# Expert stage of a decoder block: gate-up with one column group for each expert, weights in pieces of the contraction, and discarded TensorE passes ahead of weight waits

### Which function is being tuned?

```python
def expert(acc, inp):
    wg, wu, wd, c = inp
    hid = jax.nn.silu(h @ wg) * (h @ wu)
    return acc + (hid @ wd) * c[..., None].astype(h.dtype), None

out, _ = lax.scan(expert, jnp.zeros_like(h), (w_gate, w_up, w_down, jnp.moveaxis(combine, -1, 0)))
```

### Which lines change?

The four column groups of a gate-up matmul now belong to the four experts of a batch, and all the contraction is accumulated in PSUM. The gate-up weights are stored in four pieces for a batch, each with two of the eight contraction slices for all four experts, of the same 2 MB as an expert's weights before; a piece is released when its own matmuls are done. SwiGLU runs once on a batch (128 x 256) straight from PSUM, two transposes (`HT`) turn its result, and the copies, `fold` matmuls and per-expert tanh steps go. The next batch's gather is cut in two halves, one before and one after those transposes. `stay_busy` is issued ahead of each piece's wait (4 matmuls in a batch's body, 8 in the last batch), and in the last batch ahead of both down halves. The first down half gets an 11th buffer. Two small end jobs change their PSUM bank.

```diff
--- before.py
+++ after.py
...
@@ -120,7 +120,8 @@
 
 
 
-BATCH_C = ["GU0.c", "GU1.c", "T0.c", "GU2.c", "T1.c", "GU3.c", "T2.c", "T3.c", "WT.c"]
+BATCH_C = ["GU.c", "HT.c", "WT.c"]
+PIECES_GU = KT // 2
 GATHER_N, DOWN_C, FINAL_C = ["G0.n", "G1.n"], ["O0.c", "O1.c"], ["NF0.c", "NF1.c"]
 SUMMED = ((0, 0), (1, 0), (0, 1), (1, 1))
 SEG = dict(first=GATHER_N, body=BATCH_C + GATHER_N + DOWN_C, last=FINAL_C + BATCH_C + DOWN_C)
...
@@ -313,7 +314,8 @@
         s_rm, s_ra, s_re = sem("router_maxima"), sem("router_args"), sem("router_exps")
 
         s_gu = [sem(f"gate_up_loaded{i}") for i in range(6)]
-        s_dw = [[sem(f"down_half{h}_loaded{i}") for i in range(n)] for h, n in enumerate((10, 10))]
+        s_dw = [[sem(f"down_half{h}_loaded{i}") for i in range(n)] for h, n in enumerate((11, 10))]
+        s_used = sem("gate_up_pieces_used")
         s_out1 = sem("out1_loaded")
         s_sq, s_xn, s_xr, s_w = sem("squares_summed"), sem("x_normed"), sem("expert_input_done"), sem("selection_weights_ready")
         s_wr = sem("router_weights_scaled")
@@ -383,12 +385,12 @@
 
 
         slots = [ring[:, i * SLOT:(i + 1) * SLOT] for i in range(NSLOT)]
-        GU = [b.rearrange("p (k w f) -> p k w f", k=KT, w=2)
+        GU = [b.rearrange("p (k j n) -> p k j n", k=2, j=BE)
               for b in (pair_a[:, :], slots[0], slots[1], slots[3], slots[2], pair_b[:, :])]
         down_homes = (r_X[:, :], r_qkT[:, :], nsa[:, 4096:6144], r_kpad[:, :], xs[:, :, :].rearrange("p t d -> p (t d)"),
                       x[:, :, :].rearrange("p t d -> p (t d)"), q_and_ya[:, :], attention[:, :], early[:, :])
-        DW = [[b[:, 0:D] for b in down_homes] + [nsa[:, 3072:4096]], [b[:, D:2 * D] for b in down_homes] + [cst[:, C_ROT:C_ROT + D]]]
-        nf = DW[0][3]
+        DW = [[b[:, 0:D] for b in down_homes] + [nsa[:, 3072:4096], m0[:, 1024:2048]], [b[:, D:2 * D] for b in down_homes] + [cst[:, C_ROT:C_ROT + D]]]
+        nf = DW[0][1]
         NGU, NDW = len(GU), [len(homes) for homes in DW]
 
         def loads_before(homes, home, r):
@@ -413,6 +415,12 @@
         def step_out(*at):
             k, n = place(*at)
             return emptied[k], n + 1
+
+        def piece_used(r, b, i):
+
+            if i < PIECES_GU - 1:
+                return s_used, (r * NB + b) * (PIECES_GU - 1) + i + 1
+            return step_full("body", "GU.c", r, b)
 
         def rounds(eng, body):
 
...
@@ -508,12 +516,13 @@
             first_dw(9, (0,))
             sp.wait_ge(s_xr, len(PIECES))
             first_dw(9, (1,))
+            sp.wait_ge(*is_full("route1"))
+            first_dw(10, (0,))
             sp.wait_ge(s_seed, 4)
             first_dw(5)
 
             def reload_gu(e):
-                last = (e - NGU) // BE
-                sp.wait_ge(*step_full("last" if last == NB - 1 else "body", f"GU{(e - NGU) % BE}.c", 0, last))
+                sp.wait_ge(*piece_used(0, (e - NGU) // BE, (e - NGU) % BE))
                 first_gu(e)
 
             def reload_dw(b):
...
@@ -1120,11 +1129,20 @@
                     for i in range(4 * n):
                         mm(o[:, 0:P], ident, ident, True, True)
 
+                def gather_part(n, t, h, o):
+
+                    for k in range(4):
+                        ins = nc.tensor.matmul(o[:, k * P:(k + 1) * P], xe[:, t, (4 * h + k) * P:(4 * h + k + 1) * P],
+                                               selG[:, t, :, :].rearrange("p e s -> p (e s)"), start=t == 0 and k == 0, stop=t == 1,
+                                               skip_group_check=True)
+                    if t == 1:
+                        end(f"G{h}.n", ins)
+
                 def gather(n):
 
                     os = [start(f"G{h}.n") for h in range(2)]
                     for t in range(TT):
-                        if seg == "first" and isinstance(r, int):
+                        if isinstance(r, int):
                             if t == 1:
                                 stay_busy(begin("pos1"), 1)
                                 places(1)
@@ -1132,12 +1150,14 @@
                             pe.wait_ge(s_xn, t + 1)
                         pe.wait_ge(s_sel, n * TT + t + 1)
                         for h, o in enumerate(os):
-                            for k in range(4):
-                                ins = nc.tensor.matmul(o[:, k * P:(k + 1) * P], xe[:, t, (4 * h + k) * P:(4 * h + k + 1) * P],
-                                                       selG[:, t, :, :].rearrange("p e s -> p (e s)"), start=t == 0 and k == 0, stop=t == 1,
-                                                       skip_group_check=True)
-                            if t == 1:
-                                end(f"G{h}.n", ins)
+                            gather_part(n, t, h, o)
+
+                def gather_half(n, h):
+
+                    pe.wait_ge(s_sel, n * TT + TT)
+                    o = start(f"G{h}.n")
+                    for t in range(TT):
+                        gather_part(n, t, h, o)
 
                 def weight_transposes(n):
                     pe.wait_ge(s_w, n + 1)
@@ -1146,38 +1166,42 @@
                         ins = nc.tensor.transpose(o[:, t * P:(t + 1) * P], selW[:, t, :, :].rearrange("p e s -> p (e s)"), ident)
                     end(f"WT.c", ins)
 
-                def gate_up(j):
-
-                    gate_up_w, _, wait, _ = weights[j]
-                    o = start(f"GU{j}.c")
-                    if seg == "last" and j in (1, 2):
-                        stay_busy(o, 2)
-                    pe.wait_ge(*wait)
-                    for kk in range(2):
-                        if j == 0:
-                            pe.wait_ge(*step_out("body", f"G{kk}.n", r, (NB - 1 if seg == "last" else b) - 1))
-                        for c in range(4):
-                            k = 4 * kk + c
-                            ins = mm(o[c * C:(c + 1) * C, :], hg[:, k, j * C:(j + 1) * C],
-                                     gate_up_w[:, k, :, :].rearrange("p w f -> p (w f)"), kk == 0, kk == 1)
-                    end(f"GU{j}.c", ins)
-
-                def turn(j):
-
-                    out(f"GU{j}.c")
-                    o = start(f"T{j}.c")
-                    for q in range(4):
-                        ins = mm(o[:, q * C:(q + 1) * C], gu_sb[:, j % 2, q * P:(q + 1) * P], fold, True, True)
-                    end(f"T{j}.c", ins)
-
-                def down(h, o=None):
-
-                    o = start(f"O{h}.c") if o is None else o
+                def gate_up():
+
+                    o = start("GU.c")
+                    idle = start("HT.c")
+                    for i in range(PIECES_GU):
+                        w, _, wait, _ = weights[i]
+                        stay_busy(idle, 2 if seg == "last" else 1)
+                        pe.wait_ge(*wait)
+                        if i % 2 == 0:
+                            pe.wait_ge(*step_out("body", f"G{i // 2}.n", r, (NB - 1 if seg == "last" else b) - 1))
+                        for k in range(2):
+                            for j in range(BE):
+                                ins = mm(o[j * C:(j + 1) * C, :], hg[:, 2 * i + k, j * C:(j + 1) * C], w[:, k, j, :],
+                                         i == 0 and k == 0, i == PIECES_GU - 1 and k == 1)
+                        if i < PIECES_GU - 1:
+                            ins.then_inc(s_used, 1)
+                    end("GU.c", ins)
+
+                def turn_hidden():
+
+                    out("GU.c")
+                    o = bank[place(seg, "HT.c", r, b)[0]]
+                    for f in range(2):
+                        ins = nc.tensor.transpose(o[:, f * P:(f + 1) * P], hid_e[:, f * P:(f + 1) * P], ident)
+                    end("HT.c", ins)
+
+                def down(h):
+
+                    o = start(f"O{h}.c")
+                    if seg == "last":
+                        stay_busy(o, 1)
                     for j in range(BE):
                         pe.wait_ge(*weights[j][3][h])
                     for f in range(2):
                         for j in range(BE):
-                            ins = mm(o[j * C:(j + 1) * C, :], hide[:, j, f, :],
+                            ins = mm(o[j * C:(j + 1) * C, :], hide[:, f, j * C:(j + 1) * C],
                                      weights[j][1][h][:, f, :], f == 0, f == 1)
                     end(f"O{h}.c", ins)
 
@@ -1196,22 +1220,14 @@
                     for h in range(2):
                         o = start(f"NF{h}.c")
                         end(f"NF{h}.c", mm(o[:, :], ones[0:1, :], nf[0:1, h * 512:(h + 1) * 512], True, True))
-                gate_up(0)
-                gate_up(1)
-                turn(0)
-                gate_up(2)
-                turn(1)
-                gate_up(3)
-                turn(2)
-                turn(3)
+                gate_up()
+                if seg == "body":
+                    gather_half(n + 1, 0)
+                turn_hidden()
+                if seg == "body":
+                    gather_half(n + 1, 1)
```

(69 more changed lines are left out.)

### What does the profiler show before the change?

How to read it: one execution, slowest core, us unless ns; L and a number is a source line. 1 busy time by engine, 2 the same in 40 slices (tenths; PEclk the granted TensorE clock), 3 DMA queues, 4 the chain that set the end, 5 groups by cost and what they waited for, 6 DMA issues and landing times.

```text
span 493.8 us, 6410 instructions
## 1 busy us (share of the span) xinstructions
PE 468.8 (95%) x2522; PEld 261.6 (53%) x2522; DVE 209.9 (43%) x499; ACT 90.6 (18%) x245; POOL 34.0 (7%) x59
## 2 busy tenths in 40 slices
PE   8999999999999999999999989999999978869993
PEld 5599745564455545544445846455463625325451
DVE  1473029828766668779522452223121311111113
ACT  1000015214332110100011612112021201002112
POOL 2500060400000011000012100000000000000001
PEclk9999999999999999999999999999999998989997
DMA  8999669316016019879993699999999999999952
GB/s 257 393 400 304 202 223 377 134 46 297 1 57 284 0 21 416 329 291 409 366 422 121 269 385 433 410 429 429 408 429 416 420 430 407 431 413 435 413 222 88
DMA packets 21037, 150.81 MB, mean 305 GB/s; under 512 B 2996, under 2 KB 3445, under 8 KB 14477
## 3 DMA queue, kind: packets, MB, share of 16 engines
q1 hardware_dynamic: 19440, 147.36, 73.7%
q0 software_dynamic: 1328, 2.93, 2.5%
q10 hardware_dynamic: 236, 0.08, 0.1%
HBM read 147.73 MB, written 2.62 MB: 304 GB/s over the span
## 4 chain that ended last, share of the span: by engine, by line
PE 79%; DMA 8%; SPq 5%; DVE 4%; issue 2%; ACT 0%; POOLq 0%; POOL 0%; DVEq 0%; ACTq 0%
PE bank L677 38%; PE bank L702 31%; DMA ring<-in_moe_gate_up 6%; PE bank L1103 4%; PE bank L1136 4%; SPq L462 3%; PE bank L708 2%; SPq L459 2%; DMA ring<-in_dense 1%; DVE ring L1639 0%; DVE hT_and_y L1570 0%; DVE nsa L1548 0%; PE bank L1146 0%; DVE nsa L2026 0%; SPq L443 0%
## 5 line engine op out<-in xcount | busy, mean ns | idle before, releaser
L2026 DVE COPY nsa<-bank 128x512 f32<-128x512 f32 x32 | 22.1, 691 | 92.0 <-PE bank L677 71.1
L702 PE MATMUL bank<-ring,x 128*128 128x512 f32 x128 | 57.3, 594 | 0.0
L677 PE MATMUL bank<-ring,nsa 128*32 128x512 f32 x336 | 42.9, 633 | 8.6 <-DMA ring<-in_moe_gate_up 8.6
L702 PE MATMUL bank<-ring,hT_and_y 128*128 128x512 f32 x96 | 43.4, 597 | 0.0
L677 PEld LDWEIGHTS bank<-cst,nsa 128*128 128x128 f32 x256 | 30.5, 192 | 23.2 <-issue 17.8
L1479 ACT ACTIVATE nsa<-bank 128x512 f32<-128x512 f32 x32 | 19.1, 597 | 121.0 <-PE bank L677 102.7
L702 PEld LDWEIGHTS bank<-ring,x 128*128 128x128 f32 x128 | 23.8, 190 | 27.6 <-issue 27.5
L677 PE MATMUL bank<-cst,nsa 128*128 128x32 f32 x256 | 33.2, 279 | 1.2 <-DVE nsa L2026 1.2
L2036 DVE SCALAR_TENSOR_TENSOR cst<-cst,bank 128x64 f32<-128x64 f32 x32 | 7.1, 221 | 59.1 <-ACT cst L1487 59.1
L1136 PE MATMUL bank<-selection,Tb 128*128 128x128 f32 x256 | 30.2, 276 | 0.3 <-DVE selection L1955 0.3
L1103 PE MATMUL bank<-nsa,selection 128*128 128x512 f32 x64 | 29.6, 605 | 0.0
(11 more groups left out here) (264 smaller groups left out, 683.2 us busy)
## 6 DMA issues: line engine op xcount, KB each, us to landing
ring<-in_moe_gate_up SPq DMA_DIRECT2D x21, 2048.0 KB, 20.6
ring<-in_dense SPq DMA_DIRECT2D x17, 2048.0 KB, 12.3
hT_and_y<-in_moe_gate_up SPq DMA_DIRECT2D x6, 2048.0 KB, 20.3
vr_and_gr<-in_moe_gate_up SPq DMA_DIRECT2D x5, 2048.0 KB, 27.4
nsa<-in_moe_down SPq DMA_DIRECT2D x9, 512.0 KB, 15.8
windows<-in_moe_down SPq DMA_DIRECT2D x8, 512.0 KB, 18.6
qkT<-in_moe_down SPq DMA_DIRECT2D x8, 512.0 KB, 16.3
keys<-in_moe_down SPq DMA_DIRECT2D x6, 512.0 KB, 12.6
```

What stands on the lines that cost most here:

```text
L677: return nc.tensor.matmul(o, l, r, start=s, stop=e)
L702: ins = nc.tensor.matmul(o, l[:, k, :], r[:, k, :], start=first and k == 0, stop=last and k == n - 1, skip_group_check=True)
L2026: V.tensor_copy(dst, bank[k][:, src]).then_inc(emptied[k], 1)
```

### What were the times without the change?

| | us |
|---|---|
| device time, median of 3 runs | 494.63 (493.99 to 498.49) |
| profiled execution, span | 493.8 |
| PE busy | 468.8 (95%) |
| PEld busy | 261.6 (53%) |
| DVE busy | 209.9 (43%) |
| ACT busy | 90.6 (18%) |
| chain that ended last: PE / DMA / SyncE queue | 79% / 8% / 5% |
| moved by DMA | 150.81 MB, mean 305 GB/s |

### Faster or slower?

Change in run time: +0.94%.

The changed kernel takes 499.42 us (median of 18 runs, 495.95 to 502.50 but for one disturbed run of 621 us, which is left out of the ratio) where the kernel before takes 493.77 us (18 runs beside it). The ratio, estimated from the other runs and not from the two medians (which are 1.1% apart), is 1.0094, with a 95% interval of 1.0076 to 1.0112: slower by about 1%. The profiled execution has a span of 498.5 us, against 493.8.

A forecast was written before the change was run, and what follows sets the result against it. Expert weights were taken to bound the kernel until about 476 us, but TensorE the chain from 443.7 us; minus 1.7, plus 1.2, minus 0.7 and plus 3.2 gave about plus 2.0: 496.6 us, range 491.5 to 500.5.

The forecast's parts named there:

- TensorE alone is the chain in the last 50 us: From the landing of the seventh batch's fourth gate-up weights (443.7 us) to the end, passes on TensorE are paid in full.
- The last batch grows by 3.2 us: Last batch on TensorE: gate-up passes plus 4.0, turns minus 4.0, SwiGLU plus 1.4, transposes and copy plus 0.8, down pass plus 1.0.
- The seventh batch, behind the landing of its last gate-up weights, shrinks by 1.7 us: Seventh batch after that landing: two turns go (1.97 us), two short transposes come (about 0.3 us), SwiGLU hidden under half a gather.
- 0.7 more as the mean of two cases of the clock: Seventh batch's gate-up after the landing: full clock there would save another 1.5 us; half was counted, minus 0.7.
- the 2.2 estimated: Last batch: tanh and two VectorE steps of 128x256, plus 1.4 us; transposes and the hidden copy, plus 0.8 us.
- The 11th down buffer delays that landing by 1.2 us: Extra early down half (0.5 MB at 423 GB/s) lies ahead of the seventh batch's gate-up weights in a full stream: plus 1.2 us.
- Work outside the last 50 us changes nothing: Earlier batches: weights are the limit, so swapping about 4 us of turns for about 4 us of discarded passes gains nothing.
- The strongest way to a slower end: Last batch: TensorE stands for SwiGLU, down and final sums run at half rate, about 5 us more, 501.6 us; slower by over 1%: 0.20.

### Why was the prediction right, and where its sum was short?

The main cause of the measured outcome is the discarded TensorE passes, matmuls of the identity that nobody reads and that are there to keep the clock up. The kernel with the regrouped experts and no passes ahead of gate-up takes 494.02 us, 0.9995 (0.9975 to 1.0015) of the kernel before; with the passes the ratio is 1.0094. (The run without them also lacks two stretches that the kernel before has in its last batch, so it does not show what the regrouping costs with those.) By where they stand: without the passes ahead of the last batch's gate-up waits the ratio is 1.0033, so these cost about 0.61%, or 3.0 us; without those of the seven batches before it is 1.0055, 0.39% or 1.9 us less, with some 0.3% of uncertainty on either difference. The second part is not the passes' alone. It goes just as well when a router job is moved to another PSUM bank and every pass stays (1.0055).

The prediction said 496.6 us, plus 2.0, and argued that TensorE alone is the chain in the last 50 us and pays for every pass there. The direction held, and the mechanism held in the last batch. Its sum, plus 2.0, was short of the 4.7 us between the profiled spans, though the time stayed inside its range. Point by point:

- *The last batch grows by 3.2 us.* It grew by 3.61 us from its first matmul to the end of down (21.92 to 25.53). The four stretches of passes ahead of gate-up are 2.05 us each, and the gate-up matmuls between them wait for nothing. ScalarE and two VectorE steps of SwiGLU, the transposes and the hidden copy stand in the chain with 2.3 us (478.11 to 480.39), nearly the 2.2 estimated.
- *The seventh batch, behind the landing of its last gate-up weights, shrinks by 1.7 us, and by 0.7 more as the mean of two cases of the clock.* It shrank by 1.37. In the profiled execution the clock part did not come: that gate-up takes 3.41 us with passes ahead of its wait, and 3.43 without them before the change. In other executions it did: with the router job in another bank, and without the first batch's passes, the same gate-up took 1.93 and 1.92 us behind its passes, and the seventh batch shrank by 3.0 us (13.33 against 16.35). Both cases that the prediction averaged occur.
- *The 11th down buffer delays that landing by 1.2 us, because its load goes into a full stream.* This step failed. The landing came 2.15 us later, but for another reason. In the changed kernel the stream does not stay full into the expert stage. It waits for the first gate-up buffer to be released, and this came 3.57 us later (293.03 against 289.46 us), while from 292 to 294 us the DMA engines were busy for 0.05 of the time. The extra load lies ahead of that hole. With ten buffers again the landing followed the first reload by 152.74 us, with eleven by 152.81. And with eleven buffers and an early first reload (290.60 us, in the kernel without passes ahead of gate-up) the landing was at 443.50 us, no later than the 443.69 of before with ten. That the sum held a term of the right sign for this delay was luck.
- *Work outside the last 50 us changes nothing, because the weights are the limit.* This holds from the second batch to the sixth, where the DMA engines are always busy (a share of 1.00 to 1.02 from 300 to 440 us). It fails in the first, and here the sum was short: a delay of the first release beyond about 291 us is a delay of the whole stream. With the first reload at 289.46, 290.37, 290.60, 291.04 and 291.08 us the landing came at 443.5 to 443.8; with the first reload at 292.04 and 293.03 it came at 444.8 and 445.8 to 446.0, later by as much. Three things made the release late. The first gather waited 0.73 us for a PSUM bank that a router job still held. In the profiled execution the clock fell at that point, and the gather took 3.00 instead of 2.03 us. And the first gate-up now stood behind a full bank's copy on VectorE (0.79 us idle) and a stretch of passes of 1.1 us. The two waits for banks come with the regrouping and stay when the passes go, but by themselves they leave the reload at 290.60 us, early enough. With the router job in another bank the first reload came 1.95 us earlier, the landing 2.13, and the ratio fell from 1.0094 to 1.0055; without passes in the seven batches the reload came 2.0 us earlier, 1.1 of it for the passes and 0.9 because the clock did not fall in that execution, and the ratio fell to 1.0055 as well. Either edit brings the reload to about 291.1 us, so the two gains are the same 2 us.
- *The strongest way to a slower end: the clock falls while TensorE stands for SwiGLU in the last batch, 5 us.* In the profiled execution of the change it did not, and passes and down took 5.96 us. In an execution of the kernel that only lacked the first batch's passes the same 48 records took 7.59 us, with a granted clock of 0.50 (1.2 of 2.4 GHz) from 478 to 480 us. So it happens, at about 1.6 us and not 5, and not in every execution. How often it happens in the change as made was not measured.

Why the passes did not pay. In the last batch they keep the clock up: without the ones ahead of gate-up TensorE waits 2.8 us for the last piece, the next gate-up takes 3.29 instead of 1.92 us and down and its passes 7.58 instead of 5.96. That is 3.0 us for a lower clock, against 5.2 us by which the last piece starts earlier (470.94 against 476.14). In the seven batches before, they raise the clock too, and it buys nothing: from 400 to 440 us it reads 1.00 in the change and 0.75 to 0.91 without body passes, but the DMA engines are always busy there in both, and TensorE still waits 1.9 us for the weights behind a stretch of passes. At the one place where a higher clock would shorten the chain, the last gate-up of the seventh batch, it was low in three of five executions with body passes (3.35 to 3.62 us) and full in two (1.92 and 1.93), against low for all or most of it in all three without (3.03 to 3.43). The regrouping without the passes ended down 1.35 us earlier than before (480.61 against 481.96 us), but the time of the kernel did not show it beyond its interval.

The Trainium skill, page "TensorE: Matmul & The Clock Gate", Part 1 (The HAM clock gate), calls the warm-up to the full clock run-variable for the same kernel. The traces here show the like for its fall, though between two kernels that differ only in the first batch: the same instructions of the last batch, behind the same wait of 1.4 us, took 5.96 us in an execution of the change and 7.59 in one without the first batch's passes.

What stays open: the kernel without the first batch's passes alone had four runs in two groups (497.2 and 501 us), so its time does not confirm that the body passes cost only there; its trace, with the first reload at 290.37 us and the landing at 443.55, says so for one execution. The regrouping with exactly the two stretches that the last batch had before, and the router job in another bank together with no passes ahead of the last batch's gate-up, were not run. How often the clock falls in the first gather of the change as made was not measured either: all traces are of single executions.

### What carries over to other kernels?

Discarded matmuls ahead of a wait are free only if the wait outlasts them: read from the timeline whether the instruction behind them has idle time before it. Where it has none, count their length up to the landing that would bind without them, and take off what the higher clock saves: here 5.2 us less 3.0 on the way to the end of down. Where a stream of weights binds, look for the one release that starts it again after a pause, because a late copy, a bank still held or a pass ahead of that release shifts everything behind it, however long TensorE waits for weights later. And two parts of a change are best timed apart: here the regrouping without the passes showed no gain or loss, and with them the kernel lost 1%.

### What did the runs show of the hardware?

A wait of 0.73 us on TensorE was followed by the low clock in two executions (the gather behind it took 3.00 us in the change and 2.82 us without the last batch's gate-up passes) and not in four others with the same wait at the same place (2.02 us in each). A wait of 1.4 us in the last batch was followed likewise by 5.96 us in the change and by 7.59 us, at a granted clock of 0.50, in the kernel without the first batch's passes. The single executions of the changed kernel spread from 495.95 to 502.50 us, with mean granted clocks of 0.993 down to 0.985 at the two ends.
